# Two-layer decoder step on one core: squares move to ScalarE, several stages are reordered, row spreads use 128 rows

**Trace summary.** One profiled execution on the slowest core, in us unless ns is written; L12 is line 12 of the kernel. 1 busy time (PEld: TensorE's weight loads), 2 busy tenths in 40 slices (PEclk: granted clock), 3 DMA queues, 4 the chain that ended last, 5 costly groups with the idle time before them and its releaser, 6 DMA issues.

```text
span 1479.5 us, 28114 instructions
## 1 busy us (share of the span) xinstructions
PE 1424.0 (96%) x11226; PEld 1377.2 (93%) x11226; DVE 984.7 (67%) x1308; ACT 627.9 (42%) x809; POOL 194.6 (13%) x209
## 2 busy tenths in 40 slices
PE   6999989999999998999999999999999999999996
PEld 6989989999999998988989989979989999999996
DVE  6565578995379955465574773776568994389843
ACT  3432336663135523254263362454236662145511
POOL 6011040000000014014013031031120000000022
PEclk9999989999999999999999999999999999999998
DMA  6212012323323223555254263343312223323221
GB/s 239 86 58 97 30 58 88 111 88 105 105 74 114 90 92 126 186 174 190 86 197 166 85 223 138 113 170 115 114 57 86 98 94 107 100 86 101 95 89 58
DMA packets 32245, 166.05 MB, mean 112 GB/s; under 512 B 3904, under 2 KB 6224, under 8 KB 20400
## 3 DMA queue, kind: packets, MB, share of 16 engines
q1 hardware_dynamic: 21792, 126.90, 24.9%
q0 software_dynamic: 10384, 38.16, 7.6%
HBM read 140.46 MB, written 24.59 MB: 112 GB/s over the span
## 4 chain that ended last, share of the span: by engine, by line
PE 80%; DVE 11%; ACT 5%; issue 3%; DMA 0%; ACTq 0%; DVEq 0%; POOL 0%; SPq 0%
PE ps L1685 49%; PE ps L1940 16%; PE ax L1940 2%; PE ax L2106 2%; PE ax L2115 2%; DVE f_lo L1141 2%; DVE f_lo L1133 1%; PE ax L2088 1%; PE ax L2035 1%; DVE f_lo L1137 1%; PE ax L2127 1%; PE ax L1703 1%; PE ax L1711 1%; DVE h_lo L869 1%; DVE f_sum L1115 1%
## 5 line engine op out<-in xcount | busy, mean ns | idle before, releaser
L1940 PE MATMUL ps<-hs_hi,f_hi 128*128 128x260 f32 x1056 | 304.3, 288 | 18.3 <-DVE f_lo L1141 7.8
L1940 PE MATMUL ps<-hs_lo,f_hi 128*128 128x260 f32 x1056 | 300.4, 284 | 0.0
L1940 PE MATMUL ps<-hs_hi,f_lo 128*128 128x260 f32 x1056 | 300.2, 284 | 0.0
L397 ACT ACTIVATE whi<-raw 128x2048 fp32r<-128x2048 f32 (+2 forms) x75 | 126.4, 1685 | 301.4 <-PE ps L1685 292.9
L1940 PEld LDWEIGHTS ps<-hs_hi,f_hi 128*128 128x128 f32 x1056 | 200.5, 190 | 23.1 <-DVE f_lo L1141 10.4
L1685 PE MATMUL ps<-h_hi,whi 128*128 128x260 f32 x1024 | 214.4, 291 | 1.3 <-DVE wlo L889 1.2
L1685 PE MATMUL ps<-h_lo,whi 128*128 128x260 f32 x1024 | 208.1, 285 | 0.0
L1685 PE MATMUL ps<-h_hi,wlo 128*128 128x260 f32 x1024 | 208.0, 285 | 0.0
L1940 PEld LDWEIGHTS ps<-hs_lo,f_hi 128*128 128x128 f32 x1056 | 201.0, 190 | 0.0
L1940 PEld LDWEIGHTS ps<-hs_hi,f_lo 128*128 128x128 f32 x1056 | 200.7, 190 | 0.0
L864 DVE TENSOR_TENSOR wlo<-raw,whi 128x2048 fp32r<-128x2048 f32 (+2 forms) x75 | 153.7, 2050 | 49.9 <-ACT whi L397 49.9
(11 more groups left out here) (315 smaller groups left out, 2677.1 us busy)
## 6 DMA issues: line engine op xcount, KB each, us to landing
f_raw<-in_w_f SPq DMA_DIRECT2D x44, 1024.0 KB, 4.9
raw<-in_w_oi SPq DMA_DIRECT2D x24, 1024.0 KB, 5.0
sring<-in_ret_in POOLq DMA_DIRECT2D x32, 512.0 KB, 4.9
out_ret_s<-sring POOLq DMA_DIRECT2D x32, 512.0 KB, 3.0
raw<-in_w_d SPq DMA_DIRECT2D x16, 768.0 KB, 4.2
raw<-in_w_d SPq DMA_DIRECT2D x16, 640.0 KB, 3.9
raw<-in_w_e SPq DMA_DIRECT2D x8, 1024.0 KB, 5.0
raw<-in_w_oo SPq DMA_DIRECT2D x8, 1024.0 KB, 5.0
```

Source lines behind the costliest of these rows:

```text
L397: act.activation(whi[slot][:, 0:size], raw[slot][:, 0:size], ACT.Copy).then_inc(s_whi, 1)
L1940: ins = pe.matmul(bank, fw[a][:, block, P * j:P * j + P], hs[b][:, j, moving, :], start=(start and j == 0 and n == 0), stop=(j == 3 and n ...
```

**Old kernel.**

| | before |
|---|---|
| median of 3 runs (lowest to highest) | 1484.07 us (1484.05 to 1484.07) |
| profiled execution | 1481.04 us |
| its span, by the trace | 1479.5 us |
| mean granted TensorE clock | 0.981 |
| TensorE busy | 1424.0 us, 96% |
| weight loads busy | 1377.2 us, 93% |
| VectorE busy | 984.7 us, 67% |
| ScalarE busy | 627.9 us, 42% |
| GpSimd busy | 194.6 us, 13% |

**Task.**

```
def rms_norm(x, gain):    # five times: before each mixer, each FFN, and at the end
    return x * rsqrt(mean(x * x, -1) + 1e-6) * gain
...
for i in range(2):
    x = x + mixer[i](rms_norm(x, norm_mix[i]), states)          # projection, recurrence, output projection
    h = rms_norm(x, norm_ffn[i])
    x = x + (silu(h @ w_gate[i]) * (h @ w_up[i])) @ w_down[i]
return rms_norm(x, norm_final), new_states
```

**Patch.** Seven things change; the matmuls and their number stay as they are.

1. **Squares.** GpSimd's `squares` is gone. ScalarE squares each tile (`square`, L432 of the changed kernel) into a ring of buffers, four in the first norm and two in the others, and VectorE adds them to `acc` (`add_square`, L932). The first tile is squared straight into `acc`.
2. **Opening.** x and the first weight chunk are loaded alternately, the chunk in two halves; the a weights come as 16 columns and are spread into a zeroed tile. TensorE takes k = 0 to 5 of q0, q1 and a together (`first_tiles`), then the rest, with the two halves of the norm in between.
3. **Silu's table.** `first_period` ends with a Silu of a dummy, after the root of the norm, ahead of the loop.
4. **First chunk of half 0.** `chunk_early` works A11, S1, A12 over j = 0 to 2 first, then j = 3; the norm's parts come after S2 and S3. In half 1, S1 stands ahead of S2.
5. **Half 0 to half 1.** VectorE makes the sums and low parts of the first chunk ahead of taking down tiles 6 and 7.
6. **Retention.** `norm_sum(2)` comes after tile 0 and `norm_spread(2)` within tile 1. `vs` has 128 rows, and `spread_v` and the copy in `finish_rows` use all.
7. **End.** VectorE makes all y tiles; `last_squares(1)` comes ahead of part 0's y tiles.

```diff
@@ sp @@
+            load_x(0)
+            load_first(0)
+            load_x(1)
+            load_first(1)
+            sp.dma_start(wa_raw[:, 0:KT * 16], io["w_a"]).then_inc(s_wa, 16)
+            load_x(2)
+            load_x(3)
+            load(1, 1, io["w_e"], 1, W_FULL)
...
@@ act @@
+            def square(n, m, q):
+                ring = sq_ring(n)
+                if isinstance(m, int) and m == 0:
+                    want(act, s_ms, n)
+                    dst = acc
+                else:
+                    want(act, s_acc, 7 * n + (max(m - len(ring), 0) if isinstance(m, int) else m - len(ring)))
+                    dst = ring[q % len(ring)]
+                settled()
+                act.activation(dst[:], flat(x, m), ACT.Square).then_inc(s_sq, 1)
...
+                square(1, 2 * n, 2 * n)
+                square(1, 2 * n + 1, 2 * n + 1)
...
+                        act.activation(rt[:, 8:16], eps[:], ACT.Silu)
+                    f_hi_s13(g0 + 1, (f_p7, g0 + 1))
...
-                act.activation(t2[0:NS, 0:512], ax[3][0:NS, :], ACT.Copy).then_inc(r_osr, 1)
+                act.activation(t2[:, 0:512], ax[3][:], ACT.Copy).then_inc(r_osr, 1)
...
@@ dve @@
+            def add_square(n, m, q):
+                dve.wait_ge(s_sq, 8 * n + m + 1)
+                want(dve, s_acc, 7 * n + m - 1)
+                ring = sq_ring(n)
+                dve.tensor_tensor(acc[:], acc[:], ring[q % len(ring)][:], ALU.add).then_inc(s_acc, 1)
...
+            last_squares(0, 0, HT)
+            last_invert(0)
+            last_squares(1, HT, T)
+            for m in range(KT):
+                if m == Y_BEFORE_ROOT:
+                    last_invert(1)
+                y_tile(0, m)
+            for m in range(KT):
+                y_tile(1, m)
...
@@ pe @@
+            def first_tiles():
+                for k in range(KT - 2):
+                    for name in ("q0", "q1", "a"):
+                        first_part(name, k)
+                first_part("a", KT - 2)
+                norm_sum(0)
+                first_part("a", KT - 1)
+                first_part("q0", KT - 2)
+                norm_spread(0)
+                first_part("q0", KT - 1)
+                first_part("q1", KT - 2)
+                first_part("q1", KT - 1)
...
+                    for js in (range(3), range(3, 4)):
+                        f_product(blocks[A11], B11, bank_a(0), True, f_p1, 1, js)
+                        if js[0] == 0:
+                            pe.wait_ge(f_lb, g + 1)
+                        f_product(blocks[S1], T1, bank_d(0), True, f_p5, 1, js)
+                        f_product(blocks[A12], B21, bank_e(0), True, f_p2, 2, js)
...
-                    pe.matmul(ax[2][:], vsel[0:64, b:b + 1].to_broadcast([64, P]), vs[:], start=True, stop=True).then_inc(r_vb, 1)
+                    pe.matmul(ax[2][:], vsel[:, b:b + 1].to_broadcast([P, P]), vs[:], start=True, stop=True).then_inc(r_vb, 1)
                 tile_(0)
-                if not first:
+                if first:
+                    norm_sum(2)
+                else:
                     dec_out(hh - 1, 7)
-                tile_(1)
+                tile_(1, (lambda k: norm_spread(2) if k == 3 else None) if first else None)
```

More of the change, by code:

```diff
@@ L629, in tile_, with used @@
                     hi(d0 + m + 2, q, size, (s_mm, dm + m + 1))
-                    if (l, half) == (0, 1):
+                    if half == 1:
+                        used(m, q)
+                def used(m, q):
+                    if l == 0:
                         h_hi(2, m, (s_xd, done + m + 1))
-                with act.Fori(0, 3) as i:
+                    else:
+                        act.wait_ge(s_xd, done + m + 1)
+                    square(2 + 2 * l, m, q)
+                for m in range(2):
+                    tile_(m, m)
+                with act.Fori(1, 3) as i:
                     for q in range(2):
@@ L890, in _ @@
                               ALU.subtract).then_inc(s_wlo0, 1)
+            dve.wait_ge(s_wah, 1)
+            dve.tensor_tensor(wa_cols(wa_lo), wa_raw[:, 0:KT * 16].rearrange("p (k c) -> p k c", c=16),
+                              wa_cols(wa_hi).bitcast(F32), ALU.subtract).then_inc(s_wal, 1)
+            for m in range(2, 4):
+                h_lo(0, m)
             dve.wait_ge(s_whi, 1)
@@ L1216, in period @@
                     up_first(n, q)
-                    if first and half == 0:
-                        invert(2 * l + 1)
                     if final:
@@ L1225, in period @@
                         hidden(n - 1, 1 - q)
+                    if first and half == 0:
+                        invert(2 * l + 1)
                     gate_second(n, q)
@@ L1259, in tile_, with used @@
                     down_taken(l, half, m, q, lambda: lo(d0 + m + 2, q, size))
-                    if (l, half) == (0, 1):
+                    if half == 1:
+                        used(m, q)
+                def used(m, q):
+                    if l == 0:
                         h_lo(2, m)
-                with dve.Fori(0, 3) as i:
+                    if not isinstance(m, int) or m:
+                        add_square(2 + 2 * l, m, q)
+                for m in range(2):
+                    tile_(m, m)
+                with dve.Fori(1, 3) as i:
                     for q in range(2):
@@ L1932, in gate_up, with f_product @@
                 before = M_D[l][0] + 8 * half
-                def f_product(block, moving, bank, start, done, ready=None):
-                    for j in range(4):
+                def f_product(block, moving, bank, start, done, ready=None, js=range(4)):
+                    for j in js:
                         if ready is not None:
@@ L1947, in product_4, with chunk @@
                     f_product(F_BLOCK[q][A22], T4, bank_a(q), False, f_p4)
-                def chunk(n, q, first=False):
+                def chunk(n, q):
                     blocks, g = F_BLOCK[q], g0 + n
-                    early = first and half == 0
+                    first = isinstance(n, int) and n == 0
                     def product_5():
@@ L2062, in tile_ @@
                     product(m0 + t, (M_OI + t) % 2, KS, weights((t // 2) % 2, P * (t % 2), 256), h, True, True,
-                            before=h_ready(2) if start else None, after=norm_inside(2) if start else inside)
+                            before=h_ready(2) if start else None, after=inside)
                 def turn_v(b):
```

292 lines of the change are left out of this document (146 added, 146 removed).

**After the run.** Run time went down by 2.6%.

| | before | changed |
|---|---|---|
| median of the runs (lowest to highest) | 1484.06 us (1483.27 to 1484.07, 4 runs) | 1446.06 us (1438.9 to 1447.47, 4 runs) |
| profiled execution, its span | 1481.04, 1479.5 | 1447.45, 1445.9 |
| TensorE busy | 1424.0 | 1404.8 |
| mean granted clock | 0.981 | 0.985 |

The ratio is 0.9736 (95% interval 0.9702 to 0.9769): 38 us faster, where 38.3 had been summed. In a second series the same program had a median of 1439.93 us (1438.47 to 1450.88, 6 runs) against 1483.73. Two runs at a far lower mean clock (1958.04 us at 0.651, of `silu_early`, and 1566.82 us at 0.836, of the kernel before) are in no median here.

A forecast was written before the change was run, and what follows sets the result against it. TensorE, with 80% of the chain of waits, was taken as the bound. Terms summed to -38.3 us: 1442.7 from the profiled 1481.04, 1446 with the runs' median 3.0 above; forecast 1438 to 1453 (chance 0.62), 8 in 10 1435 to 1459.

The forecast's parts named there:

- the loads in the loop: Chunk loops of half 0: with Silu's table loads out, 0.95 us less a pair, -7.6 us for both layers.
- VectorE's order at half 1: Second half's entry: f_lo and sums ahead of the down tile remove TensorE's wait, 2.4 us a layer, -4.8 us.
- the sum's place ahead of retention: Retention entry: moving the norm's sum behind tile 0 removes TensorE's wait and low clock, -5.5 us.
- the 64 rows: Retention's decode-row spreads: 128 rows instead of 64 shorten the delay to following matmuls, -9.3 us, bounds -12 to 0.
- the squares behind six y tiles: Tail: taking the last tile's second half ahead of part 0's y tiles gives -4.4 us, bounds -5 to -3.
- The opening: Start to k0: cheaper h_lo without GpSimd's squares, each feeding 18 matmuls, brings k0 at 30.5 us, -7.3 us.
- The rival of a slower kernel: Squares and adds fall on the path in output projections and down stages, 21 us each: 1488 us; chance 0.04 in full.
- the rival of worthless spreads: Retention's spreads are costly for broadcast operand or weight switch, not their 64 rows: 1455 us; chance 0.15.
- the rival of table loads that stay: Table loads stay in the chunk loop or return at each Copy: 1454 us; chance 0.03.
- the entries that gain nothing: Opening and entries: TensorE comes earlier but finds ScalarE late, and the clock falls; 10 us less gain, 1456; chance 0.12.
- FFN entries: Dummy Silu and its load ahead of the chunk loop: +0.8 us in layer 0, -0.2 in layer 1, +0.6 together.
- Two signs of being wrong: TensorE waiting for residuals in the output projections; the first norm's sum coming after 25 us.

The follow-up runs named there:

- silu_early: Changed kernel with the dummy Silu moved ahead, right behind the root of the FFN's norm: median 1439.40 us, ratio to before 0.9703.
- gpsimd_squares: Changed kernel with squares and adds of the two norms behind the output projections back on GpSimd: 1443.95 us.
- spread64: Changed kernel with the 32 row spreads back at 64 rows: median 1452.1 us.
- before_rows128: Kernel before the change with the 32 row spreads over 128 rows and nothing else: median 1470.58 us, ratio to before 0.9922.
- ret_entry_undone: Changed kernel with both parts of the norm ahead of retention back inside tile 0: 1443.33 us.

**Why the prediction was right, point by point.**

The mechanisms stood: the loads in the loop, VectorE's order at half 1, the sum's place ahead of retention, the 64 rows, the squares behind six y tiles, each undone by itself, gave back what the table has for it within 0.7 us, but for half 1's entries, which gave back 8.3 us for 4.9, the rest being clock. The opening was undone in its order alone: that GpSimd's silence makes h_lo cheap there is read from the 1.617 and 0.754 us, not tested. The rival of a slower kernel fell with the measured time, and its two costs with `gpsimd_squares` and the down stages, the rival of worthless spreads with `spread64` and `before_rows128`, the rival of table loads that stay with the loop's 20.36 us. Of the entries that gain nothing one part came true: FFN entries lost 1.9 us where 0.6 had been allowed, and `silu_early` shows by what: load and dummy stood in the chain from the root to f_lo.

The number itself was helped by errors that cancel. Without layer 0's linear attention the places of the table add up to -38.4 us, where -38.3 was summed, though single ones are off by up to 2.2; and that stage and the other places of the clock then moved the traces to -33.6 and -42.4, with the median between them.

- **A term that was not in the sum.** The profile was read as if a stage that waits for nothing cost the same in every execution. Layer 0's linear attention did not: 4.8 us more in the profiled run by clock alone, none of it in others. The 3.0 us that "a measurement here can tell from no change" fit runs of the kernel before that happened to agree (1484.05 to 1484.07), and were too small by a factor of four: one program ran from 1438.47 to 1450.88.
- **Chunk loops, mis-sized.** 0.95 us a pair had been taken from half 1's 20.18 us; without loads half 0 takes 20.36, so a pair gives 0.77 and both loops 6.2 us, not 7.6.
- **Spreads, mis-sized the other way.** 0.29 us each from the rows behind; 0.35 to 0.37 by the two experiments. The 0.09 on the way in, which the prediction had in its bound only, is real.
- **Opening.** TensorE starts at 9.8 instead of 9.0, since x's first pair and half a chunk must be split before q0. The 4.2 us allowed from there came out as 4.3, but of other parts: not ten small matmuls at 0.23 us and 1.9 us of low clock, for which no row stood, but ten of the norm's sum and ten of its spread, at 0.11 us each, and a slow start of 4.7 us that cost 2.1. The slim cover of the norm's squares held: the last one was added at 24.1 us.
- **Tail.** The order gave 4.4 us, as summed; the 1.9 us behind the last y tile were not foreseen, and lie in the last store's landing (0.7) and in GpSimd's closing semaphore (1.2).
- **Two signs of being wrong came true in small.** TensorE waits for a residual in an output projection, 1.0 us once, and the first norm's sum comes at 25.65 us, after the 25 named. Neither cost what had been feared: the prediction's rival needed 1.3 us per tile, and the sum waits for nothing, since TensorE comes to it no sooner.

On the rule of the Trainium skill, "TensorE: Matmul & The Clock Gate", section on why this matters for your kernels, that a small K takes as long as a full one: here the trace agrees for 32 such matmuls in a row (3.6 us either way) and does not for one among matmuls of 128 rows, which with 64 rows costs 0.35 to 0.37 us more. The drain at a mode switch, of "TensorEngine Tiling (Array Packing)", Key Properties, is a reading that fits both; no run shows the drain itself.

**What to carry to other kernels.**

Price a wait on the bounding engine by its place and by what the clock does behind it; put what it waits for earlier in the other engine's queue, or put other work in between, before making the other engine faster (`ret_entry_undone`: about the same lateness, 5.1 us). A lone matmul of 64 rows among full ones was worth padding here (0.35 to 0.37 us each); a row of them, or a transpose that becomes twice as many matmuls, was not. Before believing two microseconds, look whether the granted clock fell in the same windows in both traces.

**What the runs showed of the hardware that was not expected.**

- The granted clock falls to its lower level (1.2 GHz) in a stage where TensorE never waits, and not in every execution of one program: mean clock of that stage 0.86, 0.97 and 1.00 in three traces with the same or nearly the same instructions, worth 0 to 8 us. Behind one and the same wait, of 1.6 or 2.46 us, it falls in some traces and not in others.
- In the first 4.5 us of TensorE's work matmuls of 128x260 start 0.22 us apart, twice the later 0.12, while the trace's granted clock for that window says 1.00 (windows of the changed kernel; 20 matmuls in 4.47 us, then 90 in 10.6, some records being missing). The record tells nothing there, the starts do. How long this lasts differs from one execution to the next, from 2.9 to 6.2 us.

```profile
9.83:14.30 4.47, 4.47 (x20) 4.47 (x21) 3.13 (x5) 4.29 (x8) 0.00 (x0) 1.00 1.03 426
14.30:24.90 10.60, 10.60 (x90) 10.60 (x89) 9.26 (x12) 6.54 (x10) 0.00 (x0) 1.00 1.00 370
```

- GpSimd beside VectorE: in the opening the same h_lo took 1.617 us on average with GpSimd squaring and 0.754 without, and an hx of the output projection 1.526 and 0.423. It is not a fixed price: ahead of retention in the kernel before, an h_lo with GpSimd's two instructions beside it for most of its time took 0.81.
